# Attention scores from high and low parts of queries and keys, with two pieces of TensorE work moved to an earlier place

**Profiler page.** How to read it: one execution, slowest core, us unless ns; L and a number is a source line. 1 busy time by engine, 2 the same in 40 slices (tenths; PEclk the granted TensorE clock), 3 DMA queues, 4 the chain that set the end, 5 groups by cost and what they waited for, 6 DMA issues and landing times.

```text
span 2105.3 us, 31936 instructions
## 1 busy us (share of the span) xinstructions
PE 1962.4 (93%) x9002; PEld 1477.8 (70%) x9002; DVE 1607.0 (76%) x2203; ACT 1301.7 (62%) x1947; POOL 439.7 (21%) x593
## 2 busy tenths in 40 slices
PE   5899998979999999999996999988999999999985
PEld 3544453567888888888872787476888888888872
DVE  1166664668999999999986433486999999999986
ACT  2214442317888888888871321125888888888871
POOL 2000001002333333333320000001333333333320
PEclk9999999989999999999998899989999999999998
DMA  9244563339999999999979230036999999999957
GB/s 338 89 181 151 209 230 107 110 109 326 376 382 390 382 377 365 378 378 363 381 294 333 72 104 16 26 145 238 369 369 371 388 398 389 384 383 377 375 208 282
DMA packets 185955, 586.53 MB, mean 279 GB/s; under 512 B 41166, under 2 KB 75006, under 8 KB 160689
## 3 DMA queue, kind: packets, MB, share of 16 engines
q1 hardware_dynamic: 145664, 529.52, 67.6%
q0 software_dynamic: 40240, 56.36, 7.4%
HBM read 597.18 MB, written 74.53 MB: 319 GB/s over the span
## 4 chain that ended last, share of the span: by engine, by line
PE 87%; DVE 7%; DMA 3%; ACT 2%; issue 1%; SPq 0%; DVEq 0%; POOLq 0%; ACTq 0%
PE pp L651 20%; PE pp L653 20%; PE pp L652 20%; PE pp L975 5%; PE pp L872 5%; PE pp L726 3%; PE pp L663 2%; PE pp L779 2%; PE pp L1002 2%; PE pp L919 1%; DMA adax<-in_ada_w 1%; PE pp L710 1%; DMA yl<-rows_of_experts 1%; PE pp L818 1%; PE pp L807 1%
## 5 line engine op out<-in xcount | busy, mean ns | idle before, releaser
L1517 DVE TENSOR_TENSOR wl<-adaw,wh 128x1024 fp32r<-128x1024 f32 x532 | 627.6, 1220 | 48.9 <-ACT wh L1184 48.3
L1184 ACT ACTIVATE wh<-adaw 128x1024 fp32r<-128x1024 f32 x532 | 541.0, 1086 | 21.0 <-PE pp L653 18.9
L651 PE MATMUL pp<-wh,xTh 128*128 128x512 f32 x1040 | 419.9, 404 | 11.9 <-DVE xTl L1638 11.9
L652 PE MATMUL pp<-wl,xTh 128*128 128x512 f32 x1040 | 408.9, 393 | 0.0
L653 PE MATMUL pp<-wh,xTl 128*128 128x512 f32 x1040 | 408.4, 393 | 0.0
L1517 DVE TENSOR_TENSOR wl<-raw,wh 128x1024 fp32r<-128x1024 f32 x260 | 307.0, 1222 | 39.1 <-ACT wh L1184 38.8
L620 POOL DMA_INDIRECT rows_of_experts<-yo,yid x130 | 133.8, 1030 | 718.3 <-ACT yo L1232 707.1
L1184 ACT ACTIVATE wh<-raw 128x1024 fp32r<-128x1024 f32 x260 | 263.7, 1082 | 0.0
L651 PE MATMUL pp<-wh,hTh 128*128 128x512 f32 x552 | 229.1, 415 | 13.5 <-DVE hTl L1526 10.0
L651 PEld LDWEIGHTS pp<-wh,xTh 128*128 128x128 f32 x1040 | 198.6, 191 | 50.1 <-DVE xTl L1638 6.2
L653 PEld LDWEIGHTS pp<-wh,xTl 128*128 128x128 f32 x1040 | 196.9, 189 | 42.2
(11 more groups left out here) (298 smaller groups left out, 2679.9 us busy)
## 6 DMA issues: line engine op xcount, KB each, us to landing
adaw<-in_exp_w_gate SPq DMA_DIRECT2D x195, 512.0 KB, 5.4
adaw<-in_exp_w_up SPq DMA_DIRECT2D x195, 512.0 KB, 6.9
adaw<-in_exp_w_down SPq DMA_DIRECT2D x65, 1024.0 KB, 7.6
raw<-in_exp_w_down SPq DMA_DIRECT2D x65, 1024.0 KB, 7.6
adaw<-in_ada_w SPq DMA_DIRECT2D x22, 2048.0 KB, 7.4
raw<-in_exp_w_gate SPq DMA_DIRECT2D x65, 512.0 KB, 4.9
raw<-in_exp_w_up SPq DMA_DIRECT2D x65, 512.0 KB, 6.8
yl<-rows_of_experts SPq DMA_DIRECT2D x16, 1536.0 KB, 9.9
```

What stands on the lines that cost most here:

```text
L651: mmul(o, lh, rh, start=start, stop=False)
L652: mmul(o, lh, rl, start=False, stop=False)
L1184: nc.scalar.activation(wh[:, u, cols], raw(r)[:, cols], ACT.Copy).then_inc(s["whd" if u == 2 else "whg"], 1)
L1517: ins = V.tensor_tensor(wl[:, u, cols], raw(r)[:, cols], wh[:, u, cols].bitcast(f32), ALU.subtract)
```

**Starting point.**

| | before |
|---|---|
| time, median of 3 (us) | 2115.57 (2112.93 to 2119.83) |
| profiled execution: its own time (us) | 2107.18 |
| profiled execution: span (us) | 2105.3 |
| granted TensorE clock, mean | 0.964 |
| TensorE matmul busy | 1962.4 us, 93% |
| VectorE busy | 1607.0 us, 76% |
| ScalarE busy | 1301.7 us, 62% |
| TensorE share of the chain that ended last | 87% |
| stretch 60 to 75 us: TensorE busy, granted clock | 9.58 of 15.00 us, 0.77 |
| stretch 200 to 240 us (attention): TensorE, VectorE, ScalarE busy, granted clock | 39.23, 27.97, 18.74 of 40.00 us, 1.00 |
| attention from its first to its last score product | 163.5 to 313.1 us |

**Reference program.**

```python
def mla_kv(ckv, k_rope, kv_norm_w, w_ukv, rope):
    kv = jnp.einsum('bnc,chd->bnhd', rmsnorm(ckv, kv_norm_w), w_ukv)
    k_nope, v = kv[..., :QK_NOPE], kv[..., QK_NOPE:]
    if rope is not None:
        k_rope = apply_rope(k_rope, rope[0], rope[1])
    k_rope = jnp.broadcast_to(k_rope[:, :, None, :], k_nope.shape[:-1] + (QK_ROPE,))
    return jnp.concatenate([k_nope, k_rope.astype(k_nope.dtype)], axis=-1), v

def mla_q(cq, q_norm_w, w_uq, rope):
    q = jnp.einsum('bnc,chd->bnhd', rmsnorm(cq, q_norm_w), w_uq)
    if rope is not None:
        q_rope = apply_rope(q[..., QK_NOPE:], rope[0][:, None], rope[1][:, None])
        q = jnp.concatenate([q[..., :QK_NOPE], q_rope], axis=-1)
    return q

def attend(q, k, v):
    scale = (QK_NOPE + QK_ROPE) ** -0.5
    s = jnp.einsum('bqhd,bkhd->bhqk', q, k).astype(jnp.float32) * scale
    p = jax.nn.softmax(s, axis=-1)
    return jnp.einsum('bhqk,bkhd->bqhd', p.astype(v.dtype), v)

# even layer: a = modulate(rmsnorm(h)), ac the same of the context
# u_a, cq, ckv, kr = split(a @ w_in); ckv_c, kr_c = split(ac @ w_in[:, latents])
# y = concat(conformer_conv(u_a), attention) @ w_out; then a mixture of 64 experts, top 6
...
```

**Change tried.** Queries and keys are each stored as a high part (written as `fp32r` by ScalarE) and a low part (the float32 value minus the high part, by VectorE), and each score tile is the sum of three `fp32r` products: high by high, high by low, low by high. For this VectorE subtracts key parts from PSUM (512 and 256 columns) and query parts (96 x 512) once per head, and ScalarE makes one more pass over each head's queries. The rope part of the keys is copied by ScalarE instead of GpSimd, and its low part is subtracted by VectorE, once for each of two buffers. The next head is formed in the second step of a head instead of the third. In the projection, the context rows are turned ahead of the fourth latent tile instead of behind it. The diff, cut to the changed lines and their neighbours:

```diff
 pT = m0l("pT", [P, 4, KEYS])
-kT = m0l("kT", [P, 2, KEYS])
-qT = m0l("qT", [P, 2, N])
+kTh = m0l("kTh", [P, 2, KEYS], f32r)
+qTh = m0l("qTh", [P, 2, N], f32r)
 vpad = m0l("vpad", [P, CC, N + 2 * PAD])
...
 oo = m0b("oo", [P, TT, HEADS * VH])
+kTl = m0b("kTl", [P, 2, KEYS], f32r)
+qTl = m0b("qTl", [P, 2, N], f32r)
+qf = m0b("qf", [P, N])
 r0b.close()
...
 bank = lambda i: pp[i // 2][:, (i % 2) * HB:(i % 2 + 1) * HB]
+CHUNKS = ((0, 0, HB), (NOPE, HB, KEYS - HB))
+key_chunk = lambda i: bank(6)[CHUNKS[i][0]:CHUNKS[i][0] + NOPE, 0:CHUNKS[i][2]]

...
 v_ps = sem("v_ps"); vv_out = sem("vv_out")
-kn_ps = sem("kn_ps"); kn_out = sem("kn_out"); kr_copy = sem("kr_copy")
+kn_ps = sem("kn_ps"); kn_out = sem("kn_out"); kl_out = sem("kl_out")
 q_ps = sem("q_ps"); qn_out = sem("qn_out"); qr_out = sem("qr_out")
...
     pool.wait_ge(pool_set, 12)
-    for b in range(2):
-        if b:
-            pool.wait_ge(kr_copy, b)
-        nc.gpsimd.tensor_copy(kT[NOPE:NOPE + ROPE, b, :], krT[NOPE:NOPE + ROPE, :]).then_inc(kr_copy, 1)
-
     for s in range(1, DEPTH * SUPERS):
...

-        pool.wait_ge(kr_copy, 2)
         cn = Counts(pool, l)
...
     for t in range(TT + TC):
+        if t == TT - 1:
+            rows_turned(1)
         if t == TT:
-            rows_turned(1)
             pe.wait_ge(t_out, 3 * KC)
...
     pe.wait_ge(wu_swap, 4)
-    pe.wait_ge(kr_copy, 2)
     pe.wait_ge(v_out, CC)
...
         if hd >= 1:
-            pe.wait_ge(pt_out, TT * (hd - 1) + 2)
-        for row0, n0, nn in ((0, 0, HB), (NOPE, HB, KEYS - HB)):
-            mmul(bank(6)[row0:row0 + NOPE, 0:nn], wukv[:, hd, 0:NOPE], ckvT[:, n0:n0 + nn], start=True, stop=True).then_inc(kn_ps, 1)
+            pe.wait_ge(pt_out, TT * (hd - 1) + 1)
+        for i, (row0, n0, nn) in enumerate(CHUNKS):
+            mmul(key_chunk(i), wukv[:, hd, 0:NOPE], ckvT[:, n0:n0 + nn], start=True, stop=True).then_inc(kn_ps, 1)
         for j in range(2):
...
     def head_read(hd):
-        pe.wait_ge(kn_out, 2 * (hd + 1))
-        pe.wait_ge(qn_out, hd + 1)
-        pe.wait_ge(qr_out, 2 * hd + 1)
+        pe.wait_ge(kn_out, 2 * (hd + 2))
+        pe.wait_ge(kl_out, 2 * (hd + 2))
+        pe.wait_ge(qn_out, 2 * hd + 1)
+        pe.wait_ge(qr_out, 3 * hd + 1)

...
         if t == 0:
-            pe.wait_ge(qr_out, 2 * hd + 2)
+            pe.wait_ge(qn_out, 2 * hd + 2)
+            pe.wait_ge(qr_out, 3 * hd + 3)
         if n >= 2:
...
         for n0, nn in ((0, HB), (HB, KEYS - HB)):
-            ins = mmul(S[n % 2][:, n0:n0 + nn], qT[0:NOPE + ROPE, hd % 2, t * P:(t + 1) * P], kT[0:NOPE + ROPE, hd % 2, n0:n0 + nn], start=True, stop=True)
+            rows, keys = slice(t * P, (t + 1) * P), slice(n0, n0 + nn)
+            ins = split_mm(S[n % 2][:, keys], qTh[0:NOPE + ROPE, hd % 2, rows], qTl[0:NOPE + ROPE, hd % 2, rows],
+                           kTh[0:NOPE + ROPE, hd % 2, keys], kTl[0:NOPE + ROPE, hd % 2, keys], True, True)
         ins.then_inc(s_ps, 1)
...
         hd, t = n // TT, n % TT
-        if t == 2 and hd + 1 < HEADS:
+        if t == 1 and hd + 1 < HEADS:
             head(hd + 1)
...
             pe.wait_ge(pt_out, n)
-        if t == 2 and hd + 1 < HEADS:
+        if t == 1 and hd + 1 < HEADS:
             head_read(hd + 1)
...
     stats(1)
-    latents(0, TT)
+    latents(0, TT - 1)
     turned(1)
...

-    latents(TT, TT + TC)
+    latents(TT - 1, TT + TC)
     act.wait_ge(lat_out, TT + TC)
...
                 nc.scalar.activation(cqT[:, j, :], bank(j), ACT.Copy, scale=qnw[:, j:j + 1]).then_inc(latT_out, 1)
+            act.wait_ge(kr_out, 1)
+            act.wait_ge(krc_out, 1)
+            for b in range(2):
+                nc.scalar.activation(kTh[NOPE:NOPE + ROPE, b, :], krT[NOPE:NOPE + ROPE, :], ACT.Copy).then_inc(kn_out, 1)
         if ci == 2:
...
     def head(hd):
-        for row0, n0, nn in ((0, 0, HB), (NOPE, HB, KEYS - HB)):
-            act.wait_ge(kn_ps, 2 * hd + (2 if row0 else 1))
-            nc.scalar.activation(kT[0:NOPE, hd % 2, n0:n0 + nn], bank(6)[row0:row0 + NOPE, 0:nn], ACT.Copy).then_inc(kn_out, 1)
+        for i, (row0, n0, nn) in enumerate(CHUNKS):
+            act.wait_ge(kn_ps, 2 * hd + i + 1)
+            nc.scalar.activation(kTh[0:NOPE, hd % 2, n0:n0 + nn], key_chunk(i), ACT.Copy).then_inc(kn_out, 1)
         act.wait_ge(q_ps, hd + 1)
-        nc.scalar.activation(qT[0:NOPE, hd % 2, :], bank(7)[0:NOPE, :], ACT.Copy, scale=ATT_SCALE).then_inc(qn_out, 1)
+        if hd:
+            act.wait_ge(qr_out, 3 * hd)
+        nc.scalar.activation(qf[0:NOPE, :], bank(7)[0:NOPE, :], ACT.Copy, scale=ATT_SCALE).then_inc(qn_out, 1)
+
+    def query_hi(hd):
+        act.wait_ge(qn_out, 2 * hd + 1)
+        act.wait_ge(qr_out, 3 * hd + 2)
+        nc.scalar.activation(qTh[0:NOPE + ROPE, hd % 2, :], qf[0:NOPE + ROPE, :], ACT.Copy).then_inc(qn_out, 1)

     head(0)
+    query_hi(0)
     for n in range(TT * HEADS):
+        if n % TT == 1 and n // TT + 1 < HEADS:
+            head(n // TT + 1)
         if n % TT == 2 and n // TT + 1 < HEADS:
-            head(n // TT + 1)
+            query_hi(n // TT + 1)
         act.wait_ge(mx, n + 1)
...
         V.tensor_tensor(vpad[:, ci, PAD:PAD + N], bank(6), csg[:, ci % 2, :], ALU.mult).then_inc(v_out, 1)
+        if ci == 2:
+            dve.wait_ge(kr_out, 1)
+            dve.wait_ge(krc_out, 1)
+            for b in range(2):
+                dve.wait_ge(kn_out, b + 1)
+                V.tensor_tensor(kTl[R0:R1, b, :], krT[R0:R1, :], kTh[R0:R1, b, :].bitcast(f32), ALU.subtract).then_inc(kl_out, 1)
         taps(14 if ci + 1 < CC else 3)
...
         dve.wait_ge(chain, steps[0])
-        dve.wait_ge(qr_out, 2 * hd + 1)
-        V.tensor_tensor(qT[R0:R1, hd % 2, :], rt[R0:R1, 0, :], rt[R0:R1, 1, :], ALU.add).then_inc(qr_out, 1)
+        dve.wait_ge(qr_out, 3 * hd + 1)
+        V.tensor_tensor(qf[R0:R1, :], rt[R0:R1, 0, :], rt[R0:R1, 1, :], ALU.add).then_inc(qr_out, 1)
+
+    def keys_lo(hd):
+
+        for i, (row0, n0, nn) in enumerate(CHUNKS):
+            dve.wait_ge(kn_out, 2 * (hd + 1) + i + 1)
+            keys = slice(n0, n0 + nn)
+            V.tensor_tensor(kTl[0:NOPE, hd % 2, keys], key_chunk(i), kTh[0:NOPE, hd % 2, keys].bitcast(f32), ALU.subtract).then_inc(kl_out, 1)
+
+    def query_lo(hd):
+
+        dve.wait_ge(qn_out, 2 * hd + 2)
+        dve.wait_ge(qr_out, 3 * hd + 2)
+        V.tensor_tensor(qTl[0:R1, hd % 2, :], qf[0:R1, :], qTh[0:R1, hd % 2, :].bitcast(f32), ALU.subtract).then_inc(qr_out, 1)

...

+    keys_lo(0)
     query(0)
+    query_lo(0)
     head_max(0)
...
         hd, t = n // TT, n % TT
-        if t == 2 and hd + 1 < HEADS:
+        if t == 1 and hd + 1 < HEADS:
+            keys_lo(hd + 1)
             query(hd + 1)
...
             head_max(n + 1)
+        if t == 2 and hd + 1 < HEADS:
+            query_lo(hd + 1)
         taps(2)
```

**Effect.** The edit saved 0.64% of the run time.

| | before | after |
|---|---|---|
| time, median (us), first five rounds | 2113.56 (2112.09 to 2119.83) | 2100.01 (2098.41 to 2102.17) |
| ratio, 95% interval | | 0.9936 (0.9920 to 0.9951) |
| profiled execution: its own time, span (us) | 2107.18, 2105.3 | 2100.79, 2098.9 |
| granted TensorE clock, mean | 0.964 | 0.965 |
| attention, first score product to last turning of exponentials | 163.5 to 315.9 us | 159.6 to 307.5 us |

The kernel became 13.5 us faster; a second set of rounds gave 2100.3 against 2112.17 us, 0.9943 (0.9927 to 0.9958), 11.9 us. The two profiled executions differ by only 6.4 us, because the first one of before was shorter than every timed run of that kernel; an experiment traces it again.

A forecast was written before the change was run, and what follows sets the result against it. TensorE was taken to bound both edited places. From 2115.6 us, 6.3 (projection) + 7.0 (scores) - 1.5 (heads) - 2.6 (start of attention) = 9.2 us less gave 2106 us, 8 in 10 between 2099 and 2113.

The forecast's parts named there:

- TensorE bounds both places: In attention TensorE is busy 39.23 of 40 us; in the projection its idle time lies on its own path.
- Projection: 6.3 us, from 4.6 us of idle time and 2.0 us of half clock: Latent projection: the fourth latent tile behind the turning covers ScalarE's scaling and keeps the clock up, say 6.3 us less.
- Scores: 1.29 to 1.07 us a step: Attention scores: three split products replace float32 ones, 0.22 us less in each of 32 steps, 7.0 us.
- At the seven heads 1.5 us of this are lost: In seven steps TensorE waits anyhow for readers of banks 6 and 7; shorter score products lengthen that, 1.5 us lost.
- The start of attention costs 2.6 us more: Start of attention: VectorE's key subtraction, ScalarE's rounding and VectorE's query subtraction, with handoffs, add 2.6 us to TensorE's 4.40 us idle.
- Moving the head a step sooner gives slack, no time of its own: Attention heads: forming the next head a step sooner gives slack to the low parts, with no time gained itself.
- The strongest way to the other side: Added VectorE and ScalarE passes stand in each of seven heads' path, 17 us more, about 2122 us; slower had chance 0.04.

**Why the prediction was right in direction and range, and which of its steps missed.**

The prediction said 2106 us (2099 to 2113) from 2115.6, 9.2 us less in its sum; measured were 2100.0 against 2113.6 us, ratio 0.9936 (0.9920 to 0.9951). **The main cause is that TensorE, which bounds the kernel there, has less to wait for and less to do ahead of the experts. Turning the context rows a tile sooner took idle and half-clock time out of the latent projection (6.6 us in the traces; timed alone 5.0 us less, 0.9978). The three-product scores shortened each score step from 1.35 to 1.14 us (timed with the earlier head, but without the projection's part: 6.6 us less, 0.9974, of which the traces show 2.5 to 3.1 us up to the output products).** Together the two parts give 11.6 us, and the whole change measured 11.9 and 13.5 us.

The first traces of the two kernels account for 9.5 us up to layer 0's first output product (338.4 against 328.9 us): 6.6 from the projection, less 2.6 at the start of attention, plus 4.5 from the scores with what the heads lose taken off, plus 1.0 behind attention. The other 2.4 to 4.0 us of the timed gain are not shown to come from the change: all that lies behind is code that was not edited. The change's second trace starts the output products only 4.9 to 5.5 us sooner than the kernel before, as half clock ahead of the latents and in them had cost it 3.6 us by the key product, and still its span is 2100.0 us.

That the sum of 9.2 us is so near to these 9.5 is in part luck: scores and heads gave 4.5 us and not 5.5, and 1.0 us of half-clock time that the sum left out made up for it.

- *TensorE bounds both places.* Held. TensorE was busy 38.92 of 40 us in attention after (200 to 240 us), and 88% of the chain that ended last is TensorE's.
- *Projection: 6.3 us, from 4.6 us of idle time and 2.0 us of half clock.* Held in the traces: the key product starts at 69.3 instead of 75.9 us, 6.6 us, which is what these two terms add up to before the prediction took 6.3. The 32 context records took 5.48 us behind the idle time; in one stretch with the fourth tile they take about 3.6, an estimate (8.74 us for all 48 records, less 16 that start every 0.32 us). The granted clock of 60 to 75 us went from 0.77 to 1.00; before, it was 0.50 from 68 to 74 us, from within the idle time to the middle of the context records. "TensorE: Matmul & The Clock Gate" of the Trainium skill (section "What's actually happening") says that the throttled clock is the default and activity releases it; the trace agrees, with 0.50 in and behind 4.6 us of idle time and 1.00 without it. Timed alone it was 5.0 us (2.8 to 6.5), less than the traces show; why is open, but in its trace the routing stretches of both layers were long (41.6 and 42.1 us, where 39.9 and 39.2 were seen before).
- *Scores: 1.29 to 1.07 us a step.* The difference held (0.21 us, 1.35 to 1.14), both levels were 0.06 to 0.07 too low. After, the first product behind float32 work is followed by the next only 0.32 us later, not 0.23; where the 0.06 us of the step before lie was not looked for. Two steps without a head went from 8.18 to 7.70 us, 0.24 a step. "FP8 and Floating Point Precision" of the Trainium skill (section "TensorE Precision Notes") describes full float32 as four passes, the products of high and low parts of both operands; by that page, an estimate, dropping low by low would leave three quarters, 1.01 of 1.35 us. The trace gives 1.14 us, 0.84: the first start of 0.32 us is in it, and the other products of 512 columns start every 0.22 to 0.24 us.
- *At the seven heads 1.5 us of this are lost.* Mis-sized: a head's period went from 19.49 to 18.98 us, 0.51 instead of 4 x 0.24 = 0.96 us, so 0.45 us a head and 3.2 us in all are lost. The shorter step does leave more of the wait (0.54 us instead of 0.39), as the prediction said. The other 0.30 us a head come with the place, behind a step that ends in the small `fold` product: forming a head adds 3.57 us to that step (6.91 against 3.34 us without one), and with the head back in the third step it adds 3.27 us (7.62 against 4.35), where the kernel before had 3.12.
- *The start of attention costs 2.6 us more.* Held to the tenth: TensorE's idle time went from 4.40 to 7.01 us, through VectorE's key passes, ScalarE's rounding and VectorE's query pass.
- *Moving the head a step sooner gives slack, no time of its own.* This step missed. With the head formed in the third step again, and the queries rounded in that step, the period was 19.31 us, 0.33 us a head worse: the head itself cost 0.30 us less there, but ScalarE's rounding of the queries came ahead of its copy of the turned exponentials, and TensorE waited 0.54 us for that, the step behind taking 0.64 us more. The kernel took 2103.4 instead of 2100.0 to 2100.3 us, each against its own rounds of the kernel before; these intervals overlap, and it is the period that shows the loss, 2.3 us over seven heads. A third step with the rounding moved elsewhere was not tried.
- *The strongest way to the other side: the added passes lie in the path of every head, 17 us.* It did not come: the key passes end 0.15 us before VectorE gets the query product, and TensorE's wait at a head grew by 0.15 us only. But it was close: with each low part made twice, 1.82 us a head more of VectorE, the period grew by 1.48 us and the kernel took 2114.0 us, all of the gain gone.
- *Left out of the sum: half-clock time elsewhere.* Behind attention TensorE waits 4.38 us for VectorE in both kernels, and what follows begins at a granted clock of 0.50. After, the half clock ended sooner: the eight records of the average took 5.24 instead of 6.27 us, and the output products began another 1.0 us sooner. At the start of attention the first two score steps ran at half clock in both kernels, and the way from the first score product to the first turning took 4.33 instead of 5.25 us; this is part of the 4.5 us above. And the routing stretches of both layers, which nobody edited, took 39.1 and 39.2 us in the change's second trace against 41.9 and 42.9 in the second trace of the kernel before: 6.5 of the 13.3 us between these two spans.

What stays open is whether the scores cause this last item. In layer 0 a second stretch of half clock, at the shared expert's products, is there in two of three traces with float32 scores (the first trace of before is without it, with 39.9 us) and in none of five with three products. The timed runs point the same way: three-product scores without the projection's part gained 6.6 us where their marks up to the output products account for 3. The traces also show what comes ahead of such a second stretch. In the four routing stretches that have one (layers 0 and 1 of two traces), TensorE had waited 1.68 to 3.30 us for the router's scores; in the twelve without, 0.68 to 1.38 us. But layer 1 is far behind the edit, and its stretch was short in the first trace of before as well. What would carry the effect there was not found, and chance is not excluded by eight traces. The experts between the two routings differ too, from 925.6 to 930.8 us, without regard to the kind of scores.

**What to carry to other kernels.**

Where a float32 product lies on TensorE's path, three products of high and low parts take 0.84 of its time here, if other engines have room to make the parts; count the passes against their waits, since the second copy cost 81% of its own length (1.48 of 1.82 us a head) where the first fitted into VectorE's waits. Look for idle time of TensorE that an independent tile can fill: filling 4.6 us gave 6.6, because the work behind it ran at a granted clock of 1.00 instead of 0.50. When an operation is added to an in-order engine, ask which copy behind it TensorE waits for, and look for a step where that copy has slack: 0.63 us of ScalarE ahead of it cost 0.64 us here, more than the 0.30 us that the other step saved.

**What the runs showed of the hardware that was not expected.**

- Executions with the same unedited routing code took 39.1 to 39.9 or 41.6 to 41.9 us for it in layer 0, and the granted clock tells them apart: 0.52 and 0.62 in two windows of 2 us in a long one, 1.00 in a short one. In both layers the clock fell there in or behind a wait of TensorE of 1.68 to 3.30 us, and did not fall again behind one of 0.68 to 1.38 us; in one of the long stretches VectorE then waited 1.10 us for what comes of its products. Two traces of one program differ by 8.0 us in span (2105.3 and 2113.3), more than either part of the change gained, and 5.7 us of that lie in the two routing stretches.
- An `fp32r` product of 512 columns behind float32 products of at most 256 columns is followed by the next 0.32 us later; behind its own kind it is 0.22 to 0.24 us. Behind the float32 query products of 512 columns, at the heads, it was 0.64 us (282.92 to 283.56).
